# Last-rows value products of two attentions: 32-column quarters in key order, or whole 64-column heads one after the other

## The edit

`last_values` is taken out. In its place fox and sb each go through the heads one after the other: for one head, five matmuls (one for each tile of keys) with the head's whole 64 features as weights, all accumulating on the same half of the array's columns; then the next head, on the other half. There are 80 such matmuls in the program in place of 160. The accumulation is started at the first key tile of every head.

```diff
-            def last_values(v, n, b, heads=range(4)):
-
-                for j in range(5):
-                    kj = min(128, T1 - 128 * j)
-                    for z2 in range(heads[0] // 2, heads[-1] // 2 + 1):
-                        for g in range(4):
-                            z = 2 * z2 + g // 2
-                            f, a = 64 * (4 * n + z) + 32 * (g % 2), 128 * (j % 4) + 32 * z
-                            ins = pe.matmul(bank(7, 32, slice(32 * g, 32 * g + 32), off=32 * z2), v[0:kj, j, f:f + 32],
-                                            b[0:kj, j // 4, a:a + 32], start=(j == 0 and z2 == heads[0] // 2), stop=(j == 4),
-                                            skip_group_check=True)
-                return ins
-
             def fox_values(n):
...
                 if n < 2:
-                    ins = last_values(va, n, b)
+                    for z in range(4):
+                        hh = 4 * n + z
+                        for j in range(5):
+                            kj = min(128, T1 - 128 * j)
+                            ins = pe.matmul(bank(7, 32, slice(64 * (z % 2), 64 * (z % 2) + 64), off=32 * (z // 2)),
+                                            va[0:kj, j, 64 * hh:64 * hh + 64], b[0:kj, j // 4, 128 * (j % 4) + 32 * z:
+                                                                                 128 * (j % 4) + 32 * z + 32],
+                                            start=(j == 0), stop=(j == 4), skip_group_check=True)
...
                 if n < 2:
-                    ins = last_values(vb, n, kt, heads)
+                    for z in heads:
+                        hh = 4 * n + z
+                        for j in range(5):
+                            kj = min(128, T1 - 128 * j)
+                            ins = pe.matmul(bank(7, 32, slice(64 * (z % 2), 64 * (z % 2) + 64), off=32 * (z // 2)),
+                                            vb[0:kj, j, 64 * hh:64 * hh + 64], kt[0:kj, j // 4, 128 * (j % 4) + 32 * z:
+                                                                                  128 * (j % 4) + 32 * z + 32],
+                                            start=(j == 0), stop=(j == 4), skip_group_check=True)
```

## What the kernel has to compute

```python
for start in range(0, seq_len, Q_BLOCK):            # Q_BLOCK = 128
    end = min(start + Q_BLOCK, seq_len)
    s = jnp.einsum('bhqd,bhkd->bhqk', q[:, :, start:end], k[:, :, :end]) * scale
    ...
    p = jax.nn.softmax(s, axis=-1)                  # fox
    outs.append(jnp.einsum('bhqk,bhkd->bhqd', p, v[:, :, :end]))
...
    a = jnp.where(causal, jnp.exp(jax.nn.log_sigmoid(z) + later), 0.0)   # sb
    outs.append(jnp.einsum('bhqk,bhkd->bhqd', a, v[:, :, :end]))
```

## Where the time went without the edit

| | before |
|---|---|
| median of 3 runs | 1542.03 us (1541.05 to 1542.34) |
| profiled execution, own time | 1542.34 us |
| profiled execution, span | 1540.5 us |
| PE busy (matmul) | 1492.9 us, 97%, 11772 instructions |
| PEld busy (weight load) | 1319.4 us, 86% |
| DVE busy | 1025.0 us, 67% |
| ACT busy | 655.0 us, 43% |
| chain that ended last | PE 83%, DVE 9%, ACT 5% |
| granted TensorE clock, mean | 0.993 of full |

### Profiler output for the unedited kernel

One profiled execution on the slowest core, in us unless ns is written; L12 is line 12 of the kernel. 1 busy time (PEld: TensorE's weight loads), 2 busy tenths in 40 slices (PEclk: granted clock), 3 DMA queues, 4 the chain that ended last, 5 costly groups with the idle time before them and its releaser, 6 DMA issues.

```text
span 1540.5 us, 27902 instructions
## 1 busy us (share of the span) xinstructions
PE 1492.9 (97%) x11772; PEld 1319.4 (86%) x11772; DVE 1025.0 (67%) x1441; ACT 655.0 (43%) x1052; POOL 23.3 (2%) x20
## 2 busy tenths in 40 slices
PE   7999999999998999999999899999989999999998
PEld 7989878889998999999777667768667999998876
DVE  5533447875446977777665766676688888885454
ACT  5433443443334222212343555446645555554343
POOL 0000000000000000000000011000000000000000
PEclk9999999999998999999999999999999999999999
DMA  5222004443222323322344213110113233222222
GB/s 183 83 83 83 16 21 161 148 160 109 105 101 74 115 103 120 121 103 101 133 149 150 92 50 110 55 35 29 35 48 110 83 110 110 106 94 79 93 96 82
DMA packets 37707, 147.74 MB, mean 96 GB/s; under 512 B 4304, under 2 KB 4432, under 8 KB 27856
## 3 DMA queue, kind: packets, MB, share of 16 engines
q1 hardware_dynamic: 36288, 142.76, 26.8%
q10 hardware_dynamic: 1152, 2.16, 0.4%
q0 software_dynamic: 144, 1.05, 0.2%
HBM read 143.86 MB, written 2.10 MB: 95 GB/s over the span
## 4 chain that ended last, share of the span: by engine, by line
PE 83%; DVE 9%; ACT 5%; issue 2%; DMA 1%; POOL 0%; ACTq 0%; DVEq 0%
PE ps L567 19%; PE ps L569 18%; PE ps L568 18%; PE ps L1488 4%; PE ps L1486 4%; PE ps L1487 4%; ACT t L1539 2%; DVE t L2264 1%; PE ps L603 1%; PE ps L604 1%; PE ps L605 1%; PE ps L751 1%; PE ps L1192 1%; PE ps L729 1%; PE ps L1161 1%
## 5 line engine op out<-in xcount | busy, mean ns | idle before, releaser
L567 PE MATMUL ps<-t 128*128 128x258 f32 (+4 forms) x2160 | 689.0, 319 | 21.9 <-DVE t L2312 8.6
L569 PE MATMUL ps<-t 128*128 128x258 f32 (+4 forms) x2160 | 677.4, 314 | 0.0
L568 PE MATMUL ps<-t 128*128 128x258 f32 (+4 forms) x2160 | 676.2, 313 | 0.0
L567 PEld LDWEIGHTS ps<-t 128*128 128x128 f32 (+1 forms) x2160 | 407.6, 189 | 66.0 <-issue 16.0
L569 PEld LDWEIGHTS ps<-t 128*128 128x128 f32 (+1 forms) x2160 | 407.3, 189 | 27.2
L568 PEld LDWEIGHTS ps<-t 128*128 128x128 f32 (+1 forms) x2160 | 408.3, 189 | 23.8
L2264 DVE TENSOR_TENSOR t<-t 128x1024 fp32r<-128x1024 f32 (+2 forms) x121 | 205.8, 1700 | 203.8 <-ACT t L1539 203.8
L1539 ACT ACTIVATE t<-t 128x1024 fp32r<-128x1024 f32 (+2 forms) x121 | 174.0, 1438 | 186.0 <-PE ps L569 173.4
L1488 PE MATMUL ps<-t 128*128 128x256 f32 x504 | 142.6, 283 | 0.0
L1486 PE MATMUL ps<-t 128*128 128x256 f32 x504 | 142.5, 283 | 0.1
L1487 PE MATMUL ps<-t 128*128 128x256 f32 x504 | 141.3, 280 | 0.0
(11 more groups left out here) (322 smaller groups left out, 1771.5 us busy)
## 6 DMA issues: line engine op xcount, KB each, us to landing
t<-in_W SPq DMA_DIRECT2D x75, 1024.0 KB, 4.8
t<-in_W SPq DMA_DIRECT2D x62, 512.0 KB, 3.2
t<-in_W SPq DMA_DIRECT2D x100, 256.0 KB, 3.5
t<-in_W SPq DMA_DIRECT2D x4, 644.0 KB, 3.8
t<-in_XT ACTq DMA_DIRECT2D x8, 264.0 KB, 7.8
out<-t SPq DMA_DIRECT2D x8, 256.0 KB, 2.7
t<-in_ROPE POOLq DMA_DIRECT2D x1, 1024.0 KB, 5.3
t<-in_CONS SPq DMA_DIRECT2D x1, 423.0 KB, 11.7
```

The costliest lines, as they stand in the source:

```text
L567: pe.matmul(out, wh, xh, start=first, stop=False)
L568: pe.matmul(out, wh, xl, start=False, stop=False)
L569: return pe.matmul(out, wl, xh, start=False, stop=last)
```

## Forecast, written ahead of the run

TensorE was taken to bound the kernel at the change: its six pieces rise from 4.3 us to 8.5, or 11.8 with a fixed part per record. Nearly all on the path, about +4.5 us on 1542.0 gives 1546.5 us, range 1543.0 to 1550.0.

## Measured

New time over old: 1.0058, so slower.

The changed kernel takes 1550.88 us (median of 4 runs, 1549.45 to 1551.40) against 1541.79 us before (4 runs on the same chip): slower, ratio 1.0058 with a 95% interval of 1.0044 to 1.0072, about 9 us.

A forecast was written before the change was run, and what follows sets the result against it.

The forecast's parts named there:

- the touched matmuls lie on TensorE's path: In fox and sb step 1 the chain of waits goes through the changed matmuls; nearly all of the added time counts.
- loads on the same 64 columns go one after the other: Within a head, five matmuls' ten records load the same 64 columns in turn, at least 53 ns a record.
- the loads are all of it: All six fox and sb pieces: 160 records at 53 ns make 8.5 us, 4.2 us more than before.
- a fixed part of some 21 ns: Possible addition to each record in the six pieces: about 74 ns a record, 11.8 us in sum, 7.5 more.
- The other side: Six pieces: 64-column loads cost 27 ns like 32-column ones, 4.3 us, time stays 1542.0 us; chance within 0.2% 0.30.

## Review

### Why the prediction was wrong

The prediction said 1546.5 us (1543.0 to 1550.0), slower; it was 1550.88. The direction and the place were right; the rise came to twice the forecast, 9.1 us in place of 4.5.

- *That the touched matmuls lie on TensorE's path*: right. The change acts in six pieces of TensorE's program, two blocks of the softmax attention (fox) and four half blocks of the stick-breaking one (sb). Their extents in the trace grew from 4.6 to 13.4 us in sum, by 8.7 us, and the medians by 9.1.
- *That loads on the same 64 columns go one after the other, at 53 ns or more a record*: right, 58 ns. With weights of 32 columns in the same order it is 31 ns. The prediction took 0.83 ns a column from the lengths of loads in the trace before, 109, 137 and 184 ns for 32, 64 and 128 columns; they give 0.88 for the first step and 0.73 for the second, so it lies between, and the two paces give (58 - 31) / 32 = 0.84. The kernel before hides these loads by turning among four strips of 32 columns: there 64 loads started 8.6 ns apart. The Trainium skill, in "TensorE: Matmul & The Clock Gate" (LDWEIGHTS), makes a load's time go by its columns, at columns / 1.2 ns. By that an estimate is 27 and 53 ns; the trace agrees as to the columns, with paces 4 to 5 ns above both.
- *That the loads are all of it, 160 x 53 = 8.5 us*: this step failed. The sum took a block for an even row of records, and put at nothing that the fifth tile of keys has 16 rows. The change visits it in each of 16 heads, so TensorE goes from 128 rows to 16 and back 16 times, where before it went once in each of six pieces. The next load starts 170 to 180 ns after the last one at each switch, in place of 58, so a head took 0.81 us, not 10 x 58 = 0.58. In place of 8.5 us the 16 heads come to 16 x 0.81 = 13.0 us: 0.8 us more by the pace of 58 ns and 3.7 more by the switches. The Trainium skill states in "TensorEngine Tiling (Array Packing)" (Key Properties) that changing the tiling mode drains TensorE. If 16 rows after 128 count as another mode, the gaps of 170 to 180 ns fit that; no run here shows the mode itself.
- *That a fixed part of some 21 ns might come on top of each record, for 7.5 us more*: nearer in size, wrong in kind. The surplus is not spread over the records; it stands at the switches. The 21 ns came from the same oversight: the 11.9 ns a record of before is a mean over a block that holds one switch, of 0.15 us, and without it the records are 8.6 ns apart, so four strips make 34 ns and not 48.
- *The other side, that a 64-column load costs no more than a 32-column one*: ruled out by 58 against 31 ns.

With 128 rows in place of the 16 in every head the pieces took 8.4 us, close to the 8.5 of the prediction, but that is luck: such loads go at 58 ns and not 53, and neighbouring heads overlap in part, which the prediction did not reckon with.

The main cause is the order, head after head, through two effects. The larger one is the 16-row tile inside each head: with it moved behind the other tiles of the block the kernel took 1545.14 us, 5.7 us less, and with the same order but 128 rows in its place (the last 16 keys left out) 1544.80 us. A switch costs twice, by its own gap and because heads do not overlap across it: a fox block of 40 loads took 3.31 us with the change, 1.78 with its 16-row matmuls at the end and 1.90 with none, less than the 40 x 58 ns = 2.3 us of one record after the other. The smaller effect is that the matmuls of one head follow each other on the same columns: with the 16-row tile last but the heads still one after the other the kernel is 3.2 us over before, and with neighbouring matmuls on the two halves of the columns in turn (whole heads in the key order of before) 1.4 us over, 1543.35 us. These 1.4 us go with the wider weights on two strips in place of four.

Of the 9.1 us, then, about 5.7 belong to the switches, 1.8 to the rest of the order and 1.4 to the width. The 95% intervals of the ratios are 1.5 to 2.2 us to either side, so by the times alone only the first part stands clear of them; the pieces in the traces give 5.2, 1.7 and 1.9 of their 8.7 us. What inside TensorE makes a switch wait stays open.

### What to carry to other kernels

Count not the matmuls but the loads on each strip of columns: the small matmuls here that followed each other on the same columns ran at the pace of their weight loads (58 ns with 64 columns, 31 with 32), and turning among strips hid it. Keep matmuls with another number of rows together, at the end of a block: one short tile in each inner loop cost about 5.7 us here, while half as many matmuls in the order of before saved nothing (1.4 us over). A sum of equal records is only right if the shapes in the row are equal, so look for the remainder tile first.

### What the runs showed of the hardware that was not expected

Heads that are written one after the other overlapped by themselves as soon as no change of rows lay between them: 32 loads of 64 columns started 38 ns apart on the mean, against 58 ns on the same columns. A change between 128 and 16 rows in each head ended this, at 170 to 180 ns from load to load each time.
